# Conditioning products in four column strips, attention pipelined one step deeper

**Profile.** The page is one execution under the profiler, slowest core; times in us unless marked ns, Lnnn a source line. Parts: engine busy times, 40 slices in busy tenths (PEclk is TensorE's granted clock), DMA queues, the critical chain, the costliest instruction groups (busy, mean ns, idle before and its releaser), DMA issues.

```text
span 1858.5 us, 28281 instructions
## 1 busy us (share of the span) xinstructions
PE 1748.7 (94%) x9464; PEld 1498.2 (81%) x9464; DVE 1414.3 (76%) x2770; ACT 678.4 (37%) x956; POOL 823.2 (44%) x629
## 2 busy tenths in 40 slices
PE   7799999999999989988699999999999999999995
PEld 1699763478599888887698898988989989899894
DVE  2622714443777999987599899898899999999997
ACT  1222233322321456677233333333333333333332
POOL 1113310011132457687565454554656555555564
PEclk9899989999999999999899999999999999999997
DMA  8121203321422343545999999999999999999992
GB/s 293 68 69 66 88 19 125 111 94 58 136 69 68 122 156 139 199 172 231 346 393 391 385 368 384 373 379 384 372 363 391 376 386 373 380 376 373 386 338 89
DMA packets 169557, 459.42 MB, mean 247 GB/s; under 512 B 14032, under 2 KB 71392, under 8 KB 167808
## 3 DMA queue, kind: packets, MB, share of 16 engines
q1 hardware_dynamic: 110384, 224.42, 34.6%
q0 software_dynamic: 57360, 208.72, 29.1%
q10 hardware_dynamic: 1728, 25.17, 3.2%
HBM read 423.31 MB, written 34.68 MB: 246 GB/s over the span
## 4 chain that ended last, share of the span: by engine, by line
PE 82%; DVE 9%; ACT 4%; DMA 3%; issue 1%; POOL 1%; ACTq 0%; SPq 0%; DVEq 0%; POOLq 0%
PE ps L632 81%; ACT piece L1115 3%; DMA g_in<-dense_gates 1%; DVE tmp L1485 0%; DMA consts_sb<-consts 0%; DMA gath<-peer_u,idx 0%; DVE stats L1970 0%; PE ps L880 0%; POOL e_lo L581 0%; DMA dense_gates<-piece 0%; DMA w_raw<-peer_uT 0%; DVE y_tok L1968 0%; DVE ps L1789 0%; DVE x0T L1464 0%; DVE hit L1799 0%
## 5 line engine op out<-in xcount | busy, mean ns | idle before, releaser
L632 PE MATMUL ps<-act_hi,w_hi 128*128 128x384 f32 (+1 forms) x1480 | 474.6, 321 | 29.9 <-DVE act_lo L1494 11.9
L632 PE MATMUL ps<-act_hi,w_lo 128*128 128x384 f32 (+1 forms) x1480 | 470.4, 318 | 0.0
L632 PE MATMUL ps<-act_lo,w_hi 128*128 128x384 f32 (+1 forms) x1480 | 469.7, 317 | 0.0
L614 POOL DMA_INDIRECT gath<-peer_v,idx x192 | 259.6, 1352 | 204.7 <-DVE f_full L1881 159.1
L614 POOL DMA_INDIRECT gath<-peer_u,idx x192 | 249.1, 1298 | 212.5 <-DVE act L1876 177.9
L632 PEld LDWEIGHTS ps<-act_hi,w_hi 128*128 128x128 f32 x1480 | 280.6, 190 | 35.8 <-issue 15.4
L632 PE MATMUL ps<-v_hi,ga_hi 128*128 128x512 f32 x768 | 299.6, 390 | 3.8 <-DVE v_lo L1865 3.8
L632 PE MATMUL ps<-v_hi,ga_lo 128*128 128x512 f32 x768 | 301.2, 392 | 0.0
L632 PE MATMUL ps<-v_lo,ga_hi 128*128 128x512 f32 x768 | 301.0, 392 | 0.0
L632 PEld LDWEIGHTS ps<-act_lo,w_hi 128*128 128x128 f32 x1480 | 280.6, 190 | 4.1
L632 PEld LDWEIGHTS ps<-act_hi,w_lo 128*128 128x128 f32 x1480 | 280.1, 189 | 0.0
(11 more groups left out here) (276 smaller groups left out, 2730.0 us busy)
## 6 DMA issues: line engine op xcount, KB each, us to landing
w_raw<-peer_uT SPq DMA_DIRECT2D x128, 512.0 KB, 7.1
v_raw<-peer_v SPq DMA_DIRECT2D x96, 512.0 KB, 9.0
w_raw<-ada SPq DMA_DIRECT2D x48, 512.0 KB, 3.4
dense_gates<-piece ACTq DMA_DIRECT2D x12, 2048.0 KB, 6.5
g_in<-dense_gates SPq DMA_DIRECT2D x32, 768.0 KB, 15.2
w_raw<-peer_v SPq DMA_DIRECT2D x32, 512.0 KB, 7.3
w_raw<-w_in SPq DMA_DIRECT2D x17, 512.0 KB, 3.2
w_raw<-w_pq SPq DMA_DIRECT2D x16, 512.0 KB, 3.5
```

What stands on the lines that cost most here:

```text
L614: pool.indirect_dma_start(out=gath[:, u % GB, :], out_offset=None, in_=table, in_offset=bass.IndirectOffsetOnAxis(ap=idx12[:, par, u:u + 1 ...
L632: return nc.tensor.matmul(out, lhsT, rhs, start=start, stop=stop)
```

**Old kernel.**

| what | value |
|---|---|
| time, median of 3 | 1860.61 us (1859.49 to 1863.5) |
| the profiled execution's own time | 1860.38 us |
| its span in the profile | 1858.5 us |
| mean granted clock of TensorE | 0.976 of full |
| PE busy | 1748.7 us, 94% of the span |
| DVE, ACT, POOL busy | 1414.3, 678.4, 823.2 us |
| chain that ended last | PE 82%, DVE 9%, ACT 4%, DMA 3% |

**Task.**

```python
mod = silu(c) @ w_ada + b_ada                 # c: 2 vectors of 1024; w_ada: 1024 x 6144
sh1, sc1, gt1, sh2, sc2, gt2 = split(mod, 6)
h = x * (1 + sc1) + sh1                       # x: layer-normalised input
z = h @ w_in
...
s = einsum('bqhd,bkhd->bhqk', q, k) * scale   # 4 heads, mask by chunks of 64
p = softmax(where(mask, s, NEG))
a_out = einsum('bhqk,bkhd->bqhd', p, v)
...
x1 = LN1(alpha * x + (1 + gt1) * mix)
x2 = LN2(alpha * x1 + (1 + gt2) * PEER(x1 * (1 + sc2) + sh2))
```

**Patch.** The eight products of a conditioning group are issued as two sets of four. The stationary operand is padded with zeros to 32 columns (`silu_pad`), and product n writes rows 32(n mod 4) to 32(n mod 4)+31 of the bank. ScalarE copies all 128 rows, and instead of a transpose a product with a matrix `fold` of ones and zeros adds the four strips and brings them into columns. Group 3 moves behind the transposes of x, and the wait for the constants moves behind groups 0 to 2. In the attention the scores run two units ahead instead of one, the product of a unit with the values stands behind the transposes of the next, and the row sums, maxima, exponentials and copies out move with it. On VectorE the low parts of the first projection's input are taken between the modulations instead of after them, and a wait between two halves of a row maximum goes.

```diff
-        silu_c = at("silu_c", [P, KD, 2], R["small"])
...
+        fold = at("fold", [P, 2], R["small"] + 960)
+        silu_pad = at("silu_pad", [P, KD, 32], R["small"] + 1024)
@@ -632,42 +633,39 @@
-            def ada_piece(g, n, bank=7):
-
-                if n == 0:
+            def ada_quad(g, q, bank=7):
+
+                if q == 0:
                     wait(pe, s["adaev"], g)
                 part = max((k for k in FIRST if k.startswith("ada") and FIRST[k] <= 4 * g), key=FIRST.get)
-                j, i = divmod(n, 2)
-                r = RING_AT[part] + 4 * g + j - FIRST[part]
-                if i == 0:
-                    pe.wait_ge(s_w[r % RING], 16 * (r // RING + 1))
-                ins = mm(ps[0:2, bank, :], silu_c[:, n, :], w_raw[:, r % RING, i * 512:(i + 1) * 512], n == 0, n == 7)
-                if i == 1:
-                    ins.then_inc(s["adaused"], 1)
+                for n in range(4 * q, 4 * q + 4):
+                    j, i = divmod(n, 2)
+                    r = RING_AT[part] + 4 * g + j - FIRST[part]
+                    strip = slice(32 * (n % 4), 32 * (n % 4) + 32)
+                    if i == 0:
+                        pe.wait_ge(s_w[r % RING], 16 * (r // RING + 1))
+                    ins = mm(ps[strip, bank, :], silu_pad[:, n, :], w_raw[:, r % RING, i * 512:(i + 1) * 512], q == 0, q == 1)
+                    if i == 1:
+                        ins.then_inc(s["adaused"], 1)
+
+            def ada_rows(g, bank=7):
+                for q in range(2):
+                    ada_quad(g, q, bank)

             def ada_columns(g, out):
                 pe.wait_ge(s["adaev"], g + 1)
                 for j in range(4):
-                    ins = nc.tensor.transpose(out[:, 2 * j:2 * j + 2], cond[0:2, j * P:(j + 1) * P], ident[0:2, 0:2])
+                    ins = mm(out[:, 2 * j:2 * j + 2], cond[:, j * P:(j + 1) * P], fold[:], True, True)
                 ins.then_inc(s["adat"], 1)

-            pe.wait_ge(s["silu"], 1)
+            pe.wait_ge(s["silu"], 2)
+            for g in range(3):
+                ada_rows(g)
+                if g == 0:
+                    pe.wait_ge(s["var"], 1)
+                ada_columns(g, ps[:, 0, 8 * g:8 * g + 8])
+
             pe.wait_ge(s_const, 16)
-            for g in range(ORDER["ada"] // 4):
-                ada_rows(g)
-                ada_columns(g, ps[:, 0, 8 * g:8 * g + 8])
-
             pe.wait_ge(s["xn"], NT)
             for k in range(KD):
                 if k >= 3:
@@ -677,6 +675,8 @@
                     out = ps[:, b0, t0:t0 + n] if t < SAMPLE else ps[:, b0 + 1, 0:DEC]
                     ins = nc.tensor.transpose(out, x_tok[0:n, t, k * P:(k + 1) * P], ident[0:n, 0:n])
                 ins.then_inc(s["xT"], 1)
+            ada_rows(3)
+            ada_columns(3, ps[:, 0, 24:32])

@@ -849,38 +849,11 @@
...
-            for i, (h, t) in enumerate(units):
-                if i + 1 < len(units):
...
-                if i >= 2:
-                    head_sums(i - 2)
+            def probabilities_out(i):
+
+                h, t = units[i]
                 t0, n_t = TILES[t]
                 kb = key_blocks(t)
...
+
+            scores(0)
+            pe.wait_ge(s["sqb"], 1)
+            for c in range(NT):
+                for g in range(GH):
+                    ins = token_sums(c, z[:, Z_GV + g], AT_B, g == 0, g == GH - 1)
+            ins.then_inc(s["rowsB"], 1)
+            scores(1)
+            ada_rows(LACED[0])
+            for i, (h, t) in enumerate(units):
+                if i == 0:
+                    pe.wait_ge(s["rowr"], 2)
+                    spread_rows(5, 3).then_inc(s["rowsB"], 1)
+                if i >= 3:
+                    head_sums(i - 3)
+                t0, n_t = TILES[t]
+                pe.wait_ge(s["pn"], i + 1)
+                if i >= 2:
+                    pe.wait_ge(s["pte"], i - 1)
+                if i == 1:
+                    pe.wait_ge(s["m"], GH)
+                for j, (k0, nk) in enumerate(key_blocks(t)):
+                    ins = nc.tensor.transpose(ps[0:nk, 2 + i % 2, j * P:j * P + n_t],
+                                              prob[0:n_t, i % 2, j * P:j * P + nk], ident[0:n_t, 0:n_t])
+                ins.then_inc(s["pt"], 1)
+                if i + 2 < len(units):
+                    scores(i + 2)
+                g, q = LACED[1 + i // 4], i % 4
+                if q == 0:
+                    laced_columns(g - 1)
+                if q < 2:
+                    ada_quad(g, q)
+                if i >= 1:
+                    probabilities_out(i - 1)
+            probabilities_out(len(units) - 1)
+            for i in range(len(units) - 3, len(units)):
+                ins = head_sums(i)
+            ins.then_inc(s["rowsB"], 1)

@@ -950,9 +959,8 @@
                             ins = mm(out, lo, act_hi[:, k, c0:c1], False, k == KD - 1)
                         if k == KD - 1:
                             ins.then_inc(s["wused"], 1)
-                    if k < 4:
-                        ada_piece(last + 1, 2 * k, 4)
-                        ada_piece(last + 1, 2 * k + 1, 4)
+                    if k in (1, 3):
+                        ada_quad(last + 1, k // 2, 4)
                     if k == 5:
                         ada_columns(last + 1, ps[:, 5, 8:16])

@@ -1115,15 +1123,17 @@
                 return nc.scalar.activation(out, in_, func, **kw)

             act.wait_ge(s_vec, 16)
-            f(silu_c[:].rearrange("p k c -> p (k c)"), vecs[:, VEC_AT["c"]:VEC_AT["c"] + 16], ACT.Silu).then_inc(s["silu"], 1)
+            act.wait_ge(s["silu"], 1)
+            f(silu_pad[:, :, 0:2], vecs[:, VEC_AT["c"]:VEC_AT["c"] + 16].rearrange("p (k c) -> p k c", c=2),
+              ACT.Silu).then_inc(s["silu"], 1)
             def ada_copy(g, bank=7):
                 act.wait_ge(s["adaused"], 4 * g + 4)
                 wait(act, s["adat"], g)
-                f(cond[0:2, :], ps[0:2, bank, :]).then_inc(s["adaev"], 1)
+                f(cond[:], ps[:, bank, :]).then_inc(s["adaev"], 1)
             for g in range(ORDER["ada"] // 4):
                 if g == 2:
-                    act.wait_ge(s["var"], 1)
+                    act.wait_ge(s["var"], 2)
                     f(std[:], rstd[:], ACT.Sqrt).then_inc(s["std"], 1)
                 ada_copy(g)
@@ -1218,7 +1228,10 @@
...
-            for i, (h, t) in enumerate(units):
+
+            def exponents(i):
+
+                h, t = units[i]
                 t0, n = TILES[t]
                 act.wait_ge(s["mx"], i + 1)
...
                 ins.then_inc(s["ex"], 1)
-                if i == 0:
-                    ada_copy(LACED[0])
+
+            exponents(0)
+            ada_copy(LACED[0])
+            for i, (h, t) in enumerate(units):
+                t0, n = TILES[t]
+                if i + 1 < len(units):
+                    exponents(i + 1)
...
-                if i % 4 == 3:
+                if i % 4 == 2:
                     ada_copy(LACED[1 + i // 4])
@@ -1442,8 +1460,12 @@
         def _(dve):
             v = nc.vector
             step = Chain(dve, s_dve)
+            v.memset(silu_pad[:], 0.0).then_inc(s["silu"], 1)
             v.memset(ones[:], 1.0)
             step(v.memset(meanvar[:], 1.0))
+
+            dve.wait_ge(s_const, 16)
+            v.tensor_reduce(fold[:], ident.rearrange("p (q r) -> p r q", r=32)[:, 0:2, :], AX.X, ALU.add).then_inc(s["var"], 1)
...
@@ -1489,9 +1511,10 @@
             dve.wait_ge(s["x0e"], KD)
             for k in range(KD):
                 modulate(tmp, x0T, k, mod[:, SC1:SC1 + KD], mod[:, SH1:SH1 + KD]).then_inc(s["h32"], 1)
-            for k in range(0, KD, 2):
-                dve.wait_ge(s["hhi"], k + 1)
-                v.tensor_tensor(act_lo[:, k], tmp[:, k], act_hi[:, k].bitcast(F32), ALU.subtract).then_inc(s["hlo"], 1)
+                if k % 2:
+                    dve.wait_ge(s["hhi"], k)
+                    v.tensor_tensor(act_lo[:, k - 1], tmp[:, k - 1], act_hi[:, k - 1].bitcast(F32),
+                                    ALU.subtract).then_inc(s["hlo"], 1)
@@ -1624,19 +1647,26 @@
...
-            for i, (h, t) in enumerate(units):
-                t0, n = TILES[t]
+            def maxima(i):
+
...
                         ins = v.tensor_reduce(rowmax[rr, i:i + 1], ps[rr, i % 2, 0:t * P + (r + 1) * CHUNK], AX.X, ALU.max)
-                        step(ins)
+                    step(ins)
...
-                if i == 0:
-                    token_scales(AT_B, 1)
+
+            maxima(0)
+            token_scales(AT_B, 1)
+            for i, (h, t) in enumerate(units):
+                n = TILES[t][1]
+                if i + 1 < len(units):
+                    maxima(i + 1)
                 dve.wait_ge(s["ex"], i + 1)
...
-                if i >= 1:
-                    head_out(i - 1)
+                if i >= 2:
+                    head_out(i - 2)
                 if i in (3, 5):
                     mix_low(i - 3)
+            head_out(len(units) - 2)
```

(31 more changed lines are left out.)

**Forecast.** The prediction took TensorE to limit two stretches, the front and the attention, with loading and a serial loop binding afterwards. Front 19, attention 9 and opening queries 4 made 32 us, so 1829 us; range 1812 to 1849 us.

**After the run.** Faster: a run takes 0.53% less time than it did.

| | before | after |
|---|---|---|
| time, median of 20 | 1859.63 us (1856.56 to 1863.5) | 1850.93 us (1834.12 to 1859.46) |
| the profiled execution's own time | 1860.38 us | 1851.82 us |
| its span | 1858.5 us | 1850.0 us |
| mean granted clock of TensorE | 0.976 | 0.955 |
| PE busy | 1748.7 us | 1732.9 us |

The ratio is 0.9947 with a 95% interval of 0.9931 to 0.9963: faster by 9 us where 31 were forecast, and outside the range. The executions also spread more than before, over 25 us instead of 7, and their times follow the clock: the fastest, 1834.1 us, has a mean of 0.962, the slowest, 1859.5 us, one of 0.946, and over the 20 the correlation of time and mean clock is -0.94.

The account below looks back on a forecast made before the run.

Parts of the forecast that it names:

- the half clock: Attention and front: gaps get TensorE half the clock, 43 us more, about 1880 us; strongest way to slower (slower: chance 0.05).
- Four strips at the price of one: Conditioning groups: four strips overlapping make eight products cost about what two did, 1.7 us for 6.97.
- The front: Stretch up to the first projection: shorter conditioning products leave it bound by loading, with x transposes moved earlier; 19 us gained.
- The loads: Front: three further groups of 2 MB at 345 GB/s end near 33 us; transposes start near 29, conditioning near 38.
- The interleaved low parts: Front: low parts interleaved with modulation, where 8.77 us of modulation stood ahead of the first; they pace the first projection.
- The attention: Attention units: 40 single products become 10 quads, but a unit only goes from 4.25 to about 3.8 us; 9 us gained.
- The serial loop: Attention: scores 2.1 us at the widest, row maximum 1.34, normalisation 0.8, transposes 0.6 remain, averaging about 3.8 us a unit.
- The order alone: Whole kernel: if strips only run one after another, interleaving and reordering alone give 8 us, about 1852 us.
- The opening queries: Opening queries, where TensorE is busy 10 of 10 us: the last group's products go too, 4 us gained.

**Why the prediction was wrong.**

**The cause of the measured outcome.** The change makes TensorE's work shorter and its waits more frequent, and the clock granted to TensorE fell to half in places that were to gain. Between 320 and 360 us it was 0.59 and 0.51, where the kernel before had 1.00; from 35 to 70 us it was 0.56, where the kernel before had 0.80. With one unused product per attention unit added to the changed kernel, the clock stayed at 0.91 or more from 300 to 360 us, the 19 steps of the attention (first to last copy of transposed probabilities) took 82.5 us instead of 93.3, and the whole went from 0.9947 to 0.9912 of the time before. With unused products in the front too it came to 0.9874, or 1838.3 us. So about 0.7%, 13 us, of the missing 22 came back with the unused products. For the attention's half of it the traces show the clock at work; for the front's half only in part. The rest is in the front, where shorter products did not shorten the way to the first output block: with the clock at 1.00 from 35 to 70 us, 14 of the 19 us forecast were still missing. Some of that was made up by a gain that the prediction had not counted: the first conditioning group of the attention, ahead of its units, became shorter too. The first copy of transposed probabilities came 8.0 us earlier (291.65 to 283.61), and only 2.1 of these are from the front.

**Which step failed.** The prediction named the half clock, but only as the way to a slower kernel of 1880 us, priced for all units at once, and put it at nothing in the sum; it kept the full clock of the kernel before. In that kernel the products that the change shortens had helped to hold the clock: in the new order with the products one after another it was 1.00, 1.00 and 0.91 from 300 to 360 us, and in four strips 0.76, 0.59 and 0.51. Over whole executions the mean clock was 0.969 to 0.976 there, and 0.946 to 0.964 in the changed kernel. The Trainium skill, in "TensorE: Matmul & The Clock Gate", Part 1, says that the throttled state is the default and activity releases it, and under "A second HAM failure mode" that idling briefly but often between groups of matmuls makes the clock oscillate. The changed kernel's trace agrees: its clock goes 0.76, 0.59, 0.51 and 1.00 in four stretches of 20 us from 300 us, with waits for the probabilities of at most 1.8 us. With the strips alone, in the old order of everything, the slowest execution shows 0.50 from 320 to 380 us with 18 waits of at most 0.7 us, and 122.3 us for the 19 steps. Was it the strips themselves? No: the kernel with strips and unused products had them all and stayed near full clock. How the number, the length and the place of the waits count against each other, no run separates.

**Four strips at the price of one.** The prediction put the eight products of a conditioning group at 1.7 us instead of 6.97; measured were 1.07 us for four at full clock, so about 2.1 for eight. Right in kind, a quarter too low.

**The front: 19 us forecast, 2.1 measured.** This is the largest miss. Only part of it is the clock: with the clock held at 1.00 from 35 to 70 us, the first output block came at 67.8 us, a gain of 4.9. The steps that were mis-sized:
- The loads. The estimate took the full rate for the weights alone (345 GB/s, where its own figures give 358), but the rows of x were still being moved (VectorE begins on the last of them at 22.8 us), so a load of the second group stands in the chain for 10.0 us and landed at 24.2 us. The rows of x were normalised only at 32.3 us. VectorE's copies of the transposes began at 34.8 instead of 29, the transposes took 9.6 us at half clock, and the conditioning was in place at 48.2 instead of 38.
- The weights of `w_in` were left out. Their ring slots are held until the fourth group of conditioning products, now behind the transposes of x, has been used: 3.35 us of load and 1.06 us of split stand in the chain. Putting that group back in front of the transposes moved the split 10 us earlier and gained nothing, for the transposes then ended 6 us later. So this was not the one cause either.
- The interleaved low parts. A pair of blocks costs about 3.4 us (two modulations 2.6, a wait for the high part, 0.76 for the low part), so the products trickle: 17.6 us from the first low part to the first copy out, where it had been 8.3 with all blocks ready. The prediction said that the projection would be paced by them but did not charge for it. From the start of the modulation to the first copy out, 17.7 us had passed before; now 21.9, and 20.4 with the clock at 1.00. With the strips in the old order, low parts after the modulations, it was 18.0, and the first output block came at 70.2 us (70.5 in the changed kernel). The clock from 35 to 70 us was 0.66 there and 0.56 in the changed kernel, each by one profile. So as the clock was granted, the new order of the front brought nothing on top of the strips; without the strips it brought 1.2 us (72.7 to 71.4).

**The attention: 9 us forecast.** The size for the units was nearly right near full clock, by two errors that cancel: a unit took 4.75 us before, not 4.25, and takes 4.34 with the unused products in it, not 3.8, together 7.8 us over the 19 steps. At the clock granted it takes 4.91, a loss of 3 us over the same steps; that the stretch still gained 3.0 us comes from what stands ahead of the units, where the first group of eight is shorter: the first copy of transposed probabilities gained 5.9 us beyond the front's 2.1. The serial loop of scores, maximum, normalisation and transposes was seen rightly: TensorE waits 7.9 us for the probabilities, where it had waited 1.0.

**The order alone: 8 us forecast, none measured.** The prediction gave the reordering and interleaving 8 us, should the strips only run one after another. With products one after another in the new order the kernel took 1865.8 us, 0.4% more than before.

**The opening queries: 4 us forecast, 3.2 measured.** Right in size; no run separates the shorter last group from the rest of that stretch.

**What to carry to other kernels.**

Before taking work off TensorE, ask what keeps its clock up: a dense engine at full clock that is made sparse can lose more per remaining product than was saved. Read the granted clock of each stretch beside the time of one and the same product, for the busy share stays at nine tenths either way. To find out whether the clock is the cause, put unused products into the gaps; if the granted clock rises and the kernel gets faster, it is. When a stage moves forward, follow each of its inputs, loads and ring slots too, up to the new place. And test each part of a reordering by itself: here the front's new order showed no gain on top of the strips.

**What the runs showed of the hardware.**

- Four float32 products with 32 stationary columns each, in four column strips of one PSUM bank, took 1.07 us at full clock and 1.93 at half; one with two columns had taken 1.02 us at full clock.
- With the strips alone, in the slowest execution, the clock fell from 1.00 to half at 308 us with waits of at most 0.7 us between matmuls, and from 320 to 380 us it was 0.50 with TensorE counted as busy more than nine tenths of the time (18.3 to 18.7 of 20 us). In the kernel with the new order and products one after another it stayed at 1.00 while busy 17.45 of 20 us. The busy share in the records does not tell which it will be, the more so as records are longer at half clock.
- The clock makes the time uncertain: 20 executions of the changed kernel spread over 25 us, those of the kernel before over 7. Almost the same unused products held the front's clock at 1.00 from 35 to 70 us in one profile and at 0.85 in the next.
- The first low part took VectorE 2.46 us in the changed kernel, while GpSimd took the low part of the weights (49.96 to 52.33 us); the later ones took 0.76. With the fourth group ahead of the transposes, where GpSimd's split was over by 45.2 us, the first took 0.76 too. That the two operations hinder each other is the likely reading; no run changed this alone.
